# Sparse attention, second half of the tokens: softmax, turn and copies by two heads at a time

**Profile.** How to read it: one execution, slowest core, us unless ns; L and a number is a source line. 1 busy time by engine, 2 the same in 40 slices (tenths; PEclk the granted TensorE clock), 3 DMA queues, 4 the chain that set the end, 5 groups by cost and what they waited for, 6 DMA issues and landing times.

```text
span 2757.6 us, 48424 instructions
## 1 busy us (share of the span) xinstructions
PE 2691.3 (98%) x20748; PEld 2058.7 (75%) x20748; DVE 1712.8 (62%) x2986; ACT 469.1 (17%) x925; POOL 98.2 (4%) x130
## 2 busy tenths in 40 slices
PE   8999999999999999999999999999999999999998
PEld 6789887776678879777776787556777777777775
DVE  3554465776355437577654764247778878877876
ACT  2230212101212121200142111220111111111111
POOL 0011300000001120000000000000000000000000
PEclk9999999999999999999999999999999999999999
DMA  6322343444233234444343433339999999999995
GB/s 268 114 108 77 146 165 119 190 172 165 107 130 123 77 132 159 166 171 159 140 153 122 166 155 141 135 139 425 416 382 384 416 386 383 415 393 376 414 416 243
DMA packets 56941, 616.83 MB, mean 224 GB/s; under 512 B 6544, under 2 KB 6800, under 8 KB 8720
## 3 DMA queue, kind: packets, MB, share of 16 engines
q1 hardware_dynamic: 54576, 602.22, 55.1%
q0 software_dynamic: 2144, 11.45, 1.0%
HBM read 612.59 MB, written 1.05 MB: 223 GB/s over the span
## 4 chain that ended last, share of the span: by engine, by line
PE 87%; DVE 7%; DMA 4%; ACT 1%; issue 1%; SPq 0%; DVEq 0%; ACTq 0%
PE ps L780 11%; PE ps L1663 10%; PE ps L1297 10%; PE ps L1309 8%; PE ps L1683 7%; PE ps L1151 7%; PE ps L820 5%; PE ps L1697 5%; PE ps L1129 3%; PE ps L1737 3%; PE ps L761 2%; DMA slabA<-in_od_exp_w 2%; PE ps L863 2%; PE ps L1163 2%; PE ps L1275 1%; DMA fbT<-in_od_exp_w 1%
## 5 line engine op out<-in xcount | busy, mean ns | idle before, releaser
L1683 PE MATMUL ps<-fbT,work 128*64 128x256 f32 x1792 | 205.7, 382 | 4.7 <-DMA fbT<-in_od_exp_w 4.7
L1151 PE MATMUL ps<-hT,slabA 128*128 128x256 f32 x832 | 188.9, 380 | 1.1 <-ACT work L2009 1.1
L1683 PEld LDWEIGHTS ps<-fbT,work 128*64 128x64 f32 x1792 | 123.7, 137 | 73.3 <-issue 11.1
L1151 PEld LDWEIGHTS ps<-hT,slabA 128*128 128x128 f32 x832 | 155.7, 190 | 23.4 <-ACT work L2009 1.9
L780 PE MATMUL ps<-hT,slabA 128*128 128x256 f32 x736 | 163.4, 381 | 0.0
L1663 PE MATMUL ps<-prm,hT 128*64 128x128 f32 x2592 | 161.5, 273 | 1.4 <-DVE resets L3213 1.3
L2304 DVE TENSOR_TENSOR work<-work 128x256 f32<-128x256 f32 (+2 forms) x201 | 81.1, 404 | 129.0 <-ACT work L1981 99.9
L1297 PEld LDWEIGHTS ps<-work 128*128 128x128 f32 x1152 | 139.5, 192 | 21.5 <-issue 21.0
L1663 PEld LDWEIGHTS ps<-prm,hT 128*64 128x64 f32 x2592 | 145.2, 136 | 11.7 <-issue 4.0
L780 PEld LDWEIGHTS ps<-hT,slabA 128*128 128x128 f32 x736 | 138.3, 190 | 20.5 <-issue 2.5
L1297 PE MATMUL ps<-work 128*128 128x128 f32 x1152 | 143.9, 275 | 0.1
(11 more groups left out here) (488 smaller groups left out, 4665.1 us busy)
## 6 DMA issues: line engine op xcount, KB each, us to landing
slabA<-in_od_exp_w SPq DMA_DIRECT2D x56, 2048.0 KB, 12.1
fbT<-in_od_exp_w SPq DMA_DIRECT2D x56, 2048.0 KB, 10.1
slabB<-in_od_exp_w SPq DMA_DIRECT2D x56, 1024.0 KB, 11.5
fbT<-in_od_exp_w SPq DMA_DIRECT2D x56, 1024.0 KB, 12.3
slabA<-in_w_in SPq DMA_DIRECT2D x24, 2048.0 KB, 8.0
slabA<-in_mlp_w SPq DMA_DIRECT2D x16, 2048.0 KB, 9.3
slabB<-in_mlp_w SPq DMA_DIRECT2D x32, 1024.0 KB, 4.8
slabA<-in_ev_ffn_w SPq DMA_DIRECT2D x11, 2048.0 KB, 7.7
```

Of the source, the lines that this page charges most:

```text
L1151: last = mm(ps[:, b, 0:T], side["gates"][:, k, c % 4 * P:(c % 4 + 1) * P], hT[:, k, :], start=(k == 0), stop=(k == KD - 1))
L1683: last = mm(ps[SMALL * j:SMALL * (j + 1), 1, 0:2 * P].rearrange("p (w n) -> p w n", w=2), xs[:, k, :], v[:, k, :, j * P:(j + 1) * P], star ...
```

**Timings so far.**

| what | value |
|---|---|
| time, median of 3 runs | 2760.39 us (2757.83 to 2761.64) |
| profiled execution: its own time, its span | 2759.37 us, 2757.6 us |
| TensorE matmuls (PE) busy | 2691.3 us, 98% |
| VectorE (DVE) busy | 1712.8 us, 62% |
| ScalarE (ACT) busy | 469.1 us, 17% |
| TensorE's granted clock, mean | 0.998 of full speed |

**Task.**

```python
def block_fn(args):                      # one block of 128 tokens
    ...
    p_c = masked_softmax(s_c, d_c >= 0) * (t >= NSA_CMP_LEN - 1)[:, None].astype(f32)
    o_c = jnp.einsum('bhqn,bnd->bqhd', p_c.astype(dt), v_cmp)
    ...
    p_s = masked_softmax(s_s, (d_s >= 0)[:, None])
    o_s = jnp.einsum('bhqk,bqkd->bqhd', p_s.astype(dt), v_g)
    ...
    p_w = masked_softmax(s_w, valid_w)
    o_w = jnp.einsum('bhqk,bkd->bqhd', p_w.astype(dt), v_wb)
    out = gb[..., 0:1] * o_c + gb[..., 1:2] * o_s + gb[..., 2:3] * o_w
```

**Patch.** For t = 1 and kinds 1 and 2, all steps between scores and output products go by halves of two heads (512 columns). VectorE does bias, maximum and subtraction for one half and then for the other; ScalarE takes the exponentials one half at a time; the weights are posted by halves and turned by halves into bank 6 and bank 7. VectorE copies bank 6, ScalarE copies bank 7, behind its copy of the projection. The output products wait for both copies. The signal `cmp_inputs` is replaced by an additional post of `nsa_inputs`.

```diff
# TensorE
+            def turn_by_halves():
+                for a in range(2):
+                    pe.wait_ge(sem("weights_ready"), due("pe", "weights_ready"))
+                    for j in range(4):
+                        last = tr(ps[:, 6 + a, j * P:(j + 1) * P], U(0)[:, (4 * a + j) * P:(4 * a + j + 1) * P], P)
+                    last.then_inc(sem("weightsT_psum"), up("weightsT_psum"))
...
                     next_inputs(i)
-                    softmax_turn(NCMP if kind == 0 else (t + 1) * P)
+                    if t and kind:
+                        turn_by_halves()
+                    else:
+                        softmax_turn(NCMP if kind == 0 else (t + 1) * P)
                     if i + 1 < 3 * NT:
                         nsa_scores(i + 1)
                     pe.wait_ge(sem("weightsT_ready"), due("pe", "weightsT_ready"))
+                    if t and kind:
+                        pe.wait_ge(sem("second_turned"), due("pe", "second_turned"))
# ScalarE
+            def exp_by_halves():
+                for a in range(2):
+                    half = U(0)[:, 512 * a:512 * (a + 1)]
+                    act.wait_ge(sem("exp_in"), due("act", "exp_in"))
+                    nc.scalar.activation(half, half, ACT.Exp).then_inc(sem("exp_out"), up("exp_out"))
+                    act.wait_ge(sem("exp_out"), at("exp_out"))
+            def second_half_turned(turns, outputs):
+                act.wait_ge(sem("weightsT_psum"), due("act", "weightsT_psum", turns))
+                act.wait_ge(sem("attn_out"), due("act", "attn_out", outputs))
+                nc.scalar.activation(U(1)[:, 512:1024], ps[:, 7, :], ACT.Copy).then_inc(sem("second_turned"), up("second_turned"))
+                act.wait_ge(sem("second_turned"), at("second_turned"))
...
-                        softmax(n)
+                        if t and kind:
+                            exp_by_halves()
+                        else:
+                            softmax(n)
                         next_inputs(3 * t + kind)
+                        if t and kind:
+                            second_half_turned(*(((6, 4) if l == 0 else (8, 5)) if kind == 1 else (2, 1)))
# VectorE
+            def softmax_by_halves(scale, table, factor, after):
+                S3 = U(0).rearrange("p (h s) -> p h s", h=4)
+                halves = [(a, S3[:, 2 * a:2 * a + 2, :]) for a in range(2)]
+                dve.wait_ge(sem("scores"), due("dve", "scores"))
+                for a, s in halves:
+                    most_ = stat[:, 16 + 2 * a:18 + 2 * a]
+                    stt(s, ps[:, 4 + a, :].rearrange("p (c s) -> p c s", c=2), scale, table[:, a], ALU.mult, ALU.add)
+                    red(most_, s, ALU.max)
+                    v.tensor_tensor(s, s, most_.unsqueeze(2).broadcast_to([P, 2, T]), ALU.subtract).then_inc(sem("exp_in"), up("exp_in"))
+                    dve.wait_ge(sem("exp_in"), at("exp_in"))
+                for a, s in halves:
+                    dve.wait_ge(sem("exp_out"), due("dve", "exp_out"))
+                    red(stat[:, 20 + 2 * a:22 + 2 * a], s, ALU.add)
+                V(v.reciprocal(stat[:, 24:28], stat[:, 20:24]))
+                factor()
+                for a, s in halves:
+                    v.tensor_tensor(s, s, stat[:, 24 + 2 * a:26 + 2 * a].unsqueeze(2).broadcast_to([P, 2, T]), ALU.mult).then_inc(sem("weights_ready"), up("weights_ready"))
+                    dve.wait_ge(sem("weights_ready"), at("weights_ready"))
+                dve.wait_ge(sem("weightsT_psum"), due("dve", "weightsT_psum"))
+                dve.wait_ge(sem(after), due("dve", after))
+                v.tensor_copy(U(1)[:, 0:512], ps[:, 6, :]).then_inc(sem("weightsT_ready"), up("weightsT_ready"))
+                dve.wait_ge(sem("weightsT_ready"), at("weightsT_ready"))
+                due("dve", "weightsT_psum")
```

More of the change, by code:

```diff
@@ L2013, in _ @@
                 two_heads(U(3, parts=HD, size=512).rearrange("p (b t) -> p b t", b=2), 0, take())
-                nc.scalar.activation(stat[:, 60:61], stat[:, 60:61], ACT.Copy).then_inc(sem("cmp_inputs"), up("cmp_inputs"))
-                act.wait_ge(sem("cmp_inputs"), at("cmp_inputs"))
+                nc.scalar.activation(stat[:, 60:61], stat[:, 60:61], ACT.Copy).then_inc(sem("nsa_inputs"), up("nsa_inputs"))
+                act.wait_ge(sem("nsa_inputs"), at("nsa_inputs"))
                 if l == 0:
@@ L2593, in _ @@
                         norm_rows(mem, U(10, 2).rearrange("p (n d) -> p n d", n=NT), t, 4)
-                dve.wait_ge(sem("cmp_inputs"), due("dve", "cmp_inputs"))
+                dve.wait_ge(sem("nsa_inputs"), due("dve", "nsa_inputs"))
                 for c in range(2):
@@ L2623, in gate @@
                                 ts(stat[:, 24:28], stat[:, 24:28], cst[:, C_TMASK:C_TMASK + 1], None, ALU.mult)
-                        softmax(n, HD ** -0.5, bias[:, t, :, :, CMP_LEN - 1::CMP_STRIDE] if kind == 0 else bias[:, t, :, :, 0:n], gate, after="attn_out" if t or kind else None)
+                        if t and kind:
+                            softmax_by_halves(HD ** -0.5, bias[:, t, :, :, 0:n], gate, "attn_out")
+                        else:
+                            softmax(n, HD ** -0.5, bias[:, t, :, :, CMP_LEN - 1::CMP_STRIDE] if kind == 0 else bias[:, t, :, :, 0:n], gate, after="attn_out" if t or kind else None)
                 dve.wait_ge(sem("attn_out"), due("dve", "attn_out"))
```

**Estimate beforehand.** The prediction took TensorE's idle gaps to bound the stage: 1.65 + 0.31 + 0.63 = 2.6 us saved per layer, 5.2 for two layers, so 2760.4 - 5.2 = 2755.2 us, 8 times in 10 between 2752.0 and 2758.8.

**Effect.** Run time stayed within half a per cent, down by 0.2%.

The time falls from 2760.39 us (median of 9 runs) to 2754.24 us (9 runs, 2753.07 to 2758.04). The ratio is 0.998 with a 95% interval of 0.9972 to 0.9988, so the gain lies between 3.3 and 7.7 us. The profiled execution took 2756.52 us; its span is 2754.6 us and its granted clock 0.998.

What follows compares the result with a forecast made beforehand.

Steps and rivals of the forecast that it cites:

- The selected branch's chain outlasts TensorE's filler by 1.65 us, and halving lets the table load and the exponentials run beside VectorE: Selected branch, before the turn: TensorE's 1.65 us wait for the weights should vanish, as ScalarE's work runs beside VectorE's half operations.
- The margin: Selected branch, second layer: first half of the weights ready near 760.9, before the filler ends at 761.56.
- The window branch's turn starts without a wait: Window branch before the change: no wait ahead of the turn; only the copy of 1024 columns idles TensorE, 1.37 us.
- 1.65 + 0.31 = 1.96 us per layer in the selected branch: Selected branch: the waits before the turn, 1.65 us, and before the output products, 0.31 us, both vanish.
- A half of 512 columns costs VectorE 0.69 us against 1.23 for the whole: VectorE's softmax operations: splitting 1024 columns into twice 512 adds about 0.15 us of work an operation.
- Both copies fit beside the next scores in the selected branch: Selected branch, before the output products: both half copies hide beside the next scores, removing TensorE's 0.31 us wait.
- 0.63 us saved in the window branch by a copy of 0.60 in place of 1.23: Window branch, before the output products: ScalarE's half is the last copy, 0.60 us in place of 1.23, saving 0.63.
- Everything behind starts that much earlier; or it waits for weight slabs that land no earlier: Later stages: the 5.2 us carries through; the strongest way to no gain is weight slabs, leaving time near 2760 us.
- The two terms: Savings per layer: 1.65 + 0.31 us in the selected branch and 0.63 us in the window branch.
- On which side of 0.2% the gain lies: Whole kernel: faster by more than 0.2% given 0.42, within it 0.53, slower 0.05.

**Why the prediction was right, and which terms were off.**

The change made the kernel faster by 6.15 us at the median (2760.39 to 2754.24, ratio 0.9972 to 0.9988) where 5.2 us were forecast. The main cause is that TensorE no longer waits for the weights of the selected branch: with the softmax put back to whole columns and only the turn and the copies by halves, 1.65 us of idle TensorE per layer came back, and the kernel saved 1.71 us over both layers in place of 5.32.

These savings are lengths of a stage, read from starts of TensorE's matmuls. The stage runs from the start of the selected branch's filler (the projection for later mixers on which TensorE works during a softmax) to the start of the projection behind the window branch's output products. It took 22.85 us in layer 1 and 22.86 in layer 2 before the change, 20.29 and 20.10 after.

The parts add up over four kernels, both layers together: turn and copies by halves 1.71 us; the selected branch's softmax by halves 3.48 (the step from the whole softmax in both branches to a whole one in the window branch alone); the window branch's softmax by halves 0.13 (0.20 when that branch is read alone). The sum is 5.32 us. It lies inside the interval of the timed gain, 3.3 to 7.7 us; the 0.8 us between it and the medians' difference cannot be told from the spread of the runs, and no run puts it anywhere.

Point by point:

- *The selected branch's chain outlasts TensorE's filler by 1.65 us, and halving lets the table load and the exponentials run beside VectorE.* Held. Loading the exponential table ahead in the unsplit kernel cut the wait from 1.65 to 0.37 us, so the load was 1.28 us of it. Halving hides the load and the rest too: after the change no wait is left at that turn. The margin was thinner than forecast: the first half of the weights was to be ready 6.9 us after VectorE's first operation, with 0.66 us to spare. It took 7.3 us in layer 1 and 7.1 in layer 2, and TensorE began the turn at 7.4. The Trainium skill (ScalarE: Activation LUTs, What ACT_TABLE_LOAD costs) gives about 1283 ns for the load, which the trace's 1.28 us agrees with, and about 2.66 us for a whole switch with its drain, which it does not: taking the switch off the path gave back 1.28 us. Where a load stands between two activations of ScalarE, in layer 1 of the kernel before, the second began 1.31 us after the first had ended (70.13 to 71.44 us). The measurement decides.
- *The window branch's turn starts without a wait.* Held, and the same load says why. Before the change, in layer 2, the chain from VectorE's first operation to the weights took 9.16 us in the selected branch and 7.88 in the window branch, which needs no load: 1.28 us less. The window branch's filler also ended later, 8.26 us after VectorE's first operation against 7.56.
- *1.65 + 0.31 = 1.96 us per layer in the selected branch.* Measured from filler to filler: 12.36 us before in both layers, 10.37 in layer 1 and 10.18 in layer 2 after, so 1.99 and 2.18 saved. The term was slightly small, since a turn that need not wait also starts its matmuls under the end of the filler. Layer 1 got less because the second half of its turn came late: its second exponential began 0.40 us after the subtraction that it waits for, against about 0.1 us in other places, the second half of the weights was ready at 87.73 us, and the second half of the turn began at 87.79.
- *A half of 512 columns costs VectorE 0.69 us against 1.23 for the whole.* Held, in every operation of this stage that goes by halves. The exponential took 0.63 us by half and 1.06 whole. The Trainium skill (ScalarE: Activation LUTs, What ACT_TABLE_LOAD costs) gives 186 ns and 0.833 ns a column for an activation with immediate scale and bias; by that, as an estimate, 0.61 and 1.04, in agreement.
- *Both copies fit beside the next scores in the selected branch.* Held. With both half copies on VectorE that branch lost 0.01 us in layer 1 and 0.06 in layer 2.
- *0.63 us saved in the window branch by a copy of 0.60 in place of 1.23.* Mis-sized: the wait fell from 1.37 to 0.83, by 0.54. The copy did take 0.60 us, but TensorE's matmuls began 0.14 us after it ended (772.37 to 772.51), where they began 0.05 us after VectorE's copy before the change. The 0.09 us between is TensorE's second wait, for `second_turned`, which the change added. And not all of the 0.54 is owed to ScalarE: with both half copies on VectorE the wait was 1.13 us. Moving the second copy to ScalarE brought 0.34 us in layer 1 and 0.39 in layer 2.
- *Everything behind starts that much earlier; or it waits for weight slabs that land no earlier.* The gain arrived at the end: the interval of the timed difference holds the stages' 5.32 us. In the profiles TensorE's listed waits for DMA add up to 9.9 us before and 10.4 after, and to 7.7 to 8.3 in the four other kernels, so no loss of that kind stands out. The timing alone would allow one of up to 2 us.

That the forecast of 2755.2 us came within 1 us of the median is in part luck. The two terms missed to opposite sides: over both layers the selected branch saved 4.17 us for 3.92 forecast, the window branch 1.15 for 1.26. The rest is within the spread of the runs, which is 5 us for the changed kernel. On which side of 0.2% the gain lies, which the forecast left open, the measured 0.12 to 0.28% leaves open too.

**What to carry to other kernels.**

Where one engine has a filler of fixed length while others run a chain, only the part of the chain that outlasts the filler is worth anything: here halving the softmax paid about 3.4 us over two layers in the branch whose chain was too long, and 0.2 us or less in the one whose chain already fitted. Look for a table load inside such a chain; moving it ahead with one tiny activation took 1.28 us out of a wait of 1.65. That edit of two lines may carry most of the gain: loaded ahead, the table saved 2.56 us over both layers, and the turn and copies by halves alone saved 1.71. If the two add, which no run here tests, the estimate is 4.27 of the 5.32 us with the softmax left whole.

When a change is worth a few microseconds in thousands, measure the stage between two starts of the same engine, which differed by at most 0.26 us between the two layers of one profile here, and take the whole span only as a check.

**What was not expected of the hardware.**

A second wait costs TensorE time of its own. Behind ScalarE's half copy its first output product began 0.14 us after the copy's end (also with the softmax put back to whole columns, 772.90 to 773.04), against 0.05 us behind VectorE's copy before the change. The engine that copies does not make the difference. In the same trace of the kernel after, TensorE's matmuls began 0.05 us after ScalarE's end at line 1164 (139.14 to 139.19 us), and 0.15 us after VectorE's end at line 1271 (446.74 to 446.88). In the two longer cases the trace holds a wait instruction of TensorE itself, 51 ns long, between the end and the matmul, and in the shorter ones none. At 772.41 us it is that of line 938, the wait for `second_turned`. By these rows the added signal costs 0.09 us per layer in the window branch.

In the first layer of every kernel with a halved softmax ScalarE began the second exponential later than its input explains. The timeline of the kernel after, first layer:

```profile
83.25 0.63 ACT L1944 ACTIVATE work<-work 128x512 f32<-128x512 f32 x1
83.36 0.69 DVE L2441 TENSOR_TENSOR work<-work,stat 128x512 f32<-128x512 f32 x1
...
84.45 0.63 ACT L1944 ACTIVATE work<-work 128x512 f32<-128x512 f32 x1 [0.57 <-DVE work L2441]
...
87.15 1.30 PE L761 MATMUL ps<-cst,work 128*128 128x128 f32 x8
```

The subtraction ended at 84.05 and the exponential began at 84.45; the turn took 1.30 us in place of 1.11. The same 0.57 us of idle ScalarE shows in the first layer of the two other kernels with a halved softmax. It is not bound to that instruction. In the second layer of the kernel after, the table load is the late one, 0.37 us behind the subtraction that ended at 755.20:

```profile
754.51 0.69 DVE L2441 TENSOR_TENSOR work<-work,stat 128x512 f32<-128x512 f32 x1
...
755.57 1.28 ACT L1944 ACT_TABLE_LOAD   x1 [1.95 <-DVE work L2441]
```

In the kernel before, first layer, it is the copy of the projection, which began 0.40 us after the filler's end against 0.10 in the second layer, and cost nothing there. What delayed ScalarE was not found. A DMA packet that the trace marks as instructions, of 8 KB, starts 0.6 to 1.0 us after each of these late starts; but such packets also start beside instructions of ScalarE that were not late (757.17 us with both copies on VectorE), so that loading of instructions is the reason is not shown.
